# Two of three modulations summed by VectorE in SBUF, with TensorE adding the partitions once per round

**Profile.** One profiled execution on the slowest core, in us unless ns is written; L12 is line 12 of the kernel. 1 busy time (PEld: TensorE's weight loads), 2 busy tenths in 40 slices (PEclk: granted clock), 3 DMA queues, 4 the chain that ended last, 5 costly groups with the idle time before them and its releaser, 6 DMA issues.

```text
span 2645.8 us, 39599 instructions
## 1 busy us (share of the span) xinstructions
PE 2525.2 (95%) x16734; PEld 1442.2 (55%) x16734; DVE 1459.0 (55%) x2251; ACT 1038.0 (39%) x1665; POOL 725.8 (27%) x967
## 2 busy tenths in 40 slices
PE   6999998999999998899999999989999999999999
PEld 3566655555555586467654444745644435844444
DVE  4469865563332226788764433379976775533341
ACT  3457743333221114677543322243253224533230
POOL 0210000527777772310022000005354562011100
PEclk8999999999999999999999999999999999999999
DMA  6520023546542221310035542232212333323340
GB/s 242 176 79 17 2 67 126 172 162 203 187 148 84 88 81 51 89 33 12 29 101 191 181 138 96 87 95 72 93 59 75 108 105 106 85 81 96 106 149 32
DMA packets 205616, 271.43 MB, mean 103 GB/s; under 512 B 10047, under 2 KB 181438, under 8 KB 196222
## 3 DMA queue, kind: packets, MB, share of 16 engines
q1 hardware_dynamic: 199054, 247.05, 28.7%
q0 software_dynamic: 5280, 18.64, 1.9%
q10 hardware_dynamic: 1104, 3.21, 0.3%
HBM read 252.62 MB, written 10.49 MB: 99 GB/s over the span
## 4 chain that ended last, share of the span: by engine, by line
PE 76%; DVE 12%; ACT 6%; DMA 3%; issue 3%; SPq 1%; POOL 1%; DVEq 0%; POOLq 0%; ACTq 0%
PE PS L320 22%; PE PS L322 21%; PE PS L321 21%; PE PS L983 2%; PE PS L552 2%; DVE SM L1076 2%; DVE WB L299 2%; DVE AR L1082 1%; ACT WB L289 1%; DMA WS<-in_mlp_w 1%; ACT AR L1026 1%; DMA WS<-in_w_ada 1%; DVE X L1358 1%; DVE GT L1367 1%; DMA AR<-in_w_ada 1%
## 5 line engine op out<-in xcount | busy, mean ns | idle before, releaser
L320 PE MATMUL PS<-H,WB 128*128 128x512 bf16 (+1 forms) x1976 | 684.7, 347 | 19.7 <-DVE WB L299 9.1
L321 PE MATMUL PS<-H,WB 128*128 128x512 bf16 (+1 forms) x1976 | 683.6, 346 | 0.0
L322 PE MATMUL PS<-H,WB 128*128 128x512 bf16 (+1 forms) x1976 | 683.2, 346 | 0.0
L299 DVE TENSOR_TENSOR WB<-WS,WB 128x2048 bf16<-128x2048 f32 (+2 forms) x154 | 350.9, 2279 | 493.7 <-ACT WB L289 493.5
L289 ACT ACTIVATE WB<-WS 128x2048 bf16<-128x2048 f32 (+2 forms) x154 | 275.3, 1788 | 531.9 <-PE PS L322 295.4
L320 PE MATMUL PS<-AR,WB 128*128 128x512 bf16 (+1 forms) x1140 | 370.2, 325 | 5.4 <-DVE WB L299 4.5
L322 PE MATMUL PS<-AR,WB 128*128 128x512 bf16 (+1 forms) x1140 | 370.1, 325 | 0.0
L321 PE MATMUL PS<-AR,WB 128*128 128x512 bf16 (+1 forms) x1140 | 370.0, 325 | 0.0
L320 PEld LDWEIGHTS PS<-H,WB 128*128 128x128 bf16 x1976 | 194.1, 98 | 245.6 <-issue 56.2
L322 PEld LDWEIGHTS PS<-H,WB 128*128 128x128 bf16 x1976 | 194.4, 98 | 166.0 <-issue 1.9
L321 PEld LDWEIGHTS PS<-H,WB 128*128 128x128 bf16 x1976 | 194.4, 98 | 159.1 <-issue 4.9
(11 more groups left out here) (461 smaller groups left out, 4160.5 us busy)
## 6 DMA issues: line engine op xcount, KB each, us to landing
WS<-in_mlp_w SPq DMA_DIRECT2D x64, 1024.0 KB, 5.3
WS<-in_w_ada SPq DMA_DIRECT2D x40, 1024.0 KB, 5.0
WS<-in_w_in SPq DMA_DIRECT2D x26, 1024.0 KB, 5.0
WS<-in_ada_w SPq DMA_DIRECT2D x24, 1024.0 KB, 4.9
WS<-in_ffn_w_in SPq DMA_DIRECT2D x44, 512.0 KB, 4.9
WS<-in_ffn_w_out SPq DMA_DIRECT2D x10, 1024.0 KB, 5.0
AR<-in_w_ada SPq DMA_DIRECT2D x8, 1024.0 KB, 13.2
e_scratch<-EB POOLq DMA_DIRECT2D x16, 512.0 KB, 3.9
```

The lines of the kernel that those rows point to most:

```text
L299: e.tensor_tensor(lo, staged_as(i, lo), hi, SUB).then_inc(dv.sem, dv.mark(("lo", i)))
L320: e.matmul(out_, l[0], r[0], start=start, stop=False)
L321: e.matmul(out_, l[0], r[1], start=False, stop=False)
L322: return e.matmul(out_, l[1], r[0], start=False, stop=stop)
```

**Timings so far.**

| | before |
|---|---|
| time, median of 3 | 2648.69 us (2648.41 to 2652.8) |
| span of the profiled execution | 2645.8 us |
| TensorE matmul busy | 2525.2 us (95%) |
| VectorE busy | 1459.0 us (55%) |
| ScalarE busy | 1038.0 us (39%) |
| GpSimd busy | 725.8 us (27%) |
| chain that ended last | PE 76%, DVE 12%, ACT 6%, DMA 3%, POOL 1% |

**Reference program.**

```python
mod_lat = (silu_c @ w_ada[i] + b_ada[i])[:, None, :]      # w_ada[i]: 1024 x 6144
mod_ctx = silu_cc @ w_ada[i] + b_ada[i]
sh_a, sc_a, g_a, sh_m, sc_m, g_m = jnp.split(mod_lat, 6, axis=-1)
...
x = layer_norm(alpha * x + g_a * y_lat, ln_g[i, 0], ln_b[i, 0])
x = layer_norm(alpha * x + g_m * sq_relu_mlp(x * (1.0 + sc_m) + sh_m, mlp_w1[i], mlp_w2[i]), ...)
```

**Change tried.** The tiles of ada1 and ada2 are cut anew: 512 rows by 512 columns (as four blocks of 128 rows) in place of 128 rows by 2048 columns. VectorE multiplies each block by its per-partition weight from SIL and adds it to a running sum in a new f32 buffer ACC with four places of 512 columns. A round fills the four places: for the first 2048 columns of ada1 two places of columns for each of the two conditioning vectors (two rounds of four tiles, eight operations a tile), for the rest four places of columns for one vector (five rounds of eight tiles, four operations a tile). After a round TensorE adds up the 128 partitions with four matmuls against ones; copying, turning and adding the bias follow as before. The rounds lie in the stages `("w1", 0)` (rounds 0 and 1, one tile in each of units 2 to 9), `w20` (2 and 3), `("w1", 1)` (4 and 5) and `w21` (6). In `("w1", i)` VectorE takes the next ordinary tile one sum later. The descriptor scratch of GpSimd's DMAs is set to 8192.

```diff
+        ACC = sb("ACC", [128, 4, 512])
...
-        BESIDE = {"wo0": ([("ada0", t) for t in range(16, 24)], 2, 4, "side5"),
-                  ("w1", 0): ([("ada1", t) for t in range(24)] + [("ada2", t) for t in range(8)], 2, 4, "side"),
-                  ("w1", 1): ([("ada2", t) for t in range(8, 24)], 1, 2, "side")}
+        BESIDE = {"wo0": ([("ada0", t) for t in range(16, 24)], 2, 4, "side5")}
...
+        ROUNDS = [("ada1", 0, (0, 1), 2), ("ada1", 0, (2, 3), 2)] + [(name, g, (0, 1, 2, 3), 1) for name, g in (("ada1", 1), ("ada1", 2), ("ada2", 0), ("ada2", 1), ("ada2", 2))]
...
+        for t in range(8):
+            weighed_at(("w1", 0), 4 * (2 + t), t // 4, t % 4)
+            weighed_at("w20", (0, t // 2), 2, t)
+            weighed_at("w20", (2, t // 3), 3, t)
+            weighed_at(("w1", 1), 2 * (2 + t), 4, t)
+            weighed_at(("w1", 1), 2 * (10 + (t // 2 if t < 4 else t - 2)), 5, t)
+            weighed_at("w21", (1, t // 2), 6, t)
+        for r, stage, n in ((0, ("w1", 0), 23), (1, ("w1", 0), 39), (2, "w20", 4), (3, "w20", 8), (4, ("w1", 1), 19), (5, "w21", 0), (6, "w21", 4)):
+            SUMMED[stage, n], TURNED[stage, n + 1] = r, r
...
+        def weighed_dve(e, i):
+
+            r, t = round_of[i]
+            name, _, chunks, nv = ROUNDS[r]
+            pair = mods[name][2]
+            w = staged(i).rearrange("p (k n) -> p k n", n=512)
+            at_w[i % NS].wait_ge(e, i)
+            if t < 2 and r:
+                pe.wait_ge(e, ("summed", r - 1))
+            for x in range(4):
+                k = 4 * (t % 2) + x
+                for v in range(nv):
+                    y, s = ACC[:, v * len(chunks) + t // 2, :], SIL[:, pair, k, v:v + 1]
+                    if k == 0:
+                        e.tensor_scalar(y, w[:, x, :], s, None, MUL).then_inc(dv.sem, dv.mark(("weighed", r, t // 2, v, k)))
+                    else:
+                        dv.wait_ge(e, ("weighed", r, t // 2, v, k - 1))
+                        e.scalar_tensor_tensor(out=y, in0=w[:, x, :], scalar=s, in1=y, op0=MUL, op1=ADD).then_inc(dv.sem, dv.mark(("weighed", r, t // 2, v, k), ("weighed tile", i), ("weighed", r)))
+
+        def summed_pe(e, r, ring):
+
+            bank(e, ring, ("summed", r))
+            dv.wait_ge(e, ("weighed", r))
+            for q in range(4):
+                m = e.matmul(ps(bank_of["summed", r], 512, slice(32 * q, 32 * q + 32)), mat["ones"][:, 0:32], ACC[:, q, :], start=True, stop=True)
+            m.then_inc(pe.sem, pe.mark(("summed", r)))
...
-                low_halves(e, next_tiles(("w1", i), t))
+                low_halves(e, next_tiles(("w1", i), t) - (n % (2 * len(segs)) == 0))
...
-    nc = bacc.Bacc("TRN2", target_bir_lowering=False, num_devices=1)
+    nc = bacc.Bacc("TRN2", target_bir_lowering=False, num_devices=1, dynamic_dma_scratch_size=8192)
```

More of the change, by code:

```diff
@@ L252, in tile @@
                 tiles.append((src, nk, n, whole, sum(not t[3] and not t[5] for t in tiles), home))
-            if home:
+            if home or whole == "weighed":
                 return i
@@ L267, in load_tiles @@
                 if i >= NS:
-                    if tiles[i - NS][3]:
+                    if tiles[i - NS][3] == "weighed":
+                        dv.wait_ge(e, ("weighed tile", i - NS))
+                    elif tiles[i - NS][3]:
                         pe.wait_ge(e, ("w", i - NS))
@@ L294, in low_halves @@
                 nth["dve"] += 1
+                if tiles[i][3] == "weighed":
+                    weighed_dve(e, i)
                 if tiles[i][3]:
@@ L339, in sums @@
                     w, hi, lo = tile(e, (tag, i, c), src[k0 * 128:(k0 + nk) * 128, c0:c0 + nc_], nk, nc_, whole)
-                    if front and c == 0:
-                        front(e, i)
+                    if front:
+                        front(e, i, c)
                     for key, off, M in ms:
@@ L537, in build @@
         FIRST = [arena(6144 + t * 2048, 2048) for t in range(8)]
-        SETS = [(name, g) for name in ("ada0", "ada1", "ada2") for g in range(3)]
+        SETS = [("ada0", g) for g in range(3)]
         def ada_pe(e, name, t, ring="side"):
@@ L605, in beside_sum, with weighed_at @@
             return ts[unit * per + r] if name and r < per else None, (name, t // 8) if r == per and t % 8 == 7 else None
+        ROUNDS = [("ada1", 0, (0, 1), 2), ("ada1", 0, (2, 3), 2)] + [(name, g, (0, 1, 2, 3), 1) for name, g in (("ada1", 1), ("ada1", 2), ("ada2", 0), ("ada2", 1), ("ada2", 2))]
+        WEIGHED, SUMMED, TURNED = {}, {}, {}
+        round_of = {}
+        def weighed_at(stage, n, r, *ts):
+            WEIGHED.setdefault((stage, n), []).extend((r, t) for t in ts)
+        for t in range(8):
[5 more added lines that the diff above has]
+            weighed_at("w21", (1, t // 2), 6, t)
@@ new lines, in build, with weighed_pe @@
+        for r, stage, n in ((0, ("w1", 0), 23), (1, ("w1", 0), 39), (2, "w20", 4), (3, "w20", 8), (4, ("w1", 1), 19), (5, "w21", 0), (6, "w21", 4)):
+            SUMMED[stage, n], TURNED[stage, n + 1] = r, r
+        def weighed_pe(e, stage, n):
+            for r, t in WEIGHED.get((stage, n), ()):
+                name, g, chunks, _ = ROUNDS[r]
+                c0 = g * 2048 + chunks[t // 2] * 512
+                round_of[tile(e, (stage, "weighed", r, t), mods[name][0][t % 2 * 512:t % 2 * 512 + 512, c0:c0 + 512], 4, 512, "weighed")] = r, t
@@ new lines, in summed_pe, with summed_act @@
+        def summed_pe(e, r, ring):
[4 more added lines that the diff above has]
+            m.then_inc(pe.sem, pe.mark(("summed", r)))
+        def summed_act(e, r):
+            pe.wait_ge(e, ("summed", r), ("round turned", r - 1) if r else ("turned", "ada0", 2))
+            e.activation(MROWS, ps(bank_of["summed", r]), COPY).then_inc(ac.sem, ac.mark(("summed rows", r), ("free", ("summed", r))))
@@ new lines, in round_turn_pe, with round_dve @@
+        def round_turn_pe(e, r, ring):
+            bank(e, ring, ("round turned", r))
+            ac.wait_ge(e, ("summed rows", r))
+            for b in range(4):
+                m = e.transpose(at(("round turned", r), 128, b * 128), MROWS[:, b * 128:(b + 1) * 128], ident)
+            m.then_inc(pe.sem, pe.mark(("round turned", r)))
+        def round_dve(e, r):
+            name, g, chunks, nv = ROUNDS[r]
+            _, _, _, bias, dst = mods[name]
+            nc_, c0 = len(chunks), 16 * g + 4 * chunks[0]
+            pe.wait_ge(e, ("round turned", r))
+            dv.wait_ge(e, "biases")
+            for v in range(nv):
+                o = dst[:, c0:c0 + 4 * nc_, v].rearrange("p (j b) -> p j b", b=4)
+                x = at(("round turned", r), 512).rearrange("p (b j z) -> p j b z", b=4, z=32)[:, v * nc_:(v + 1) * nc_, :, 0]
+                y = bias[:, c0:c0 + 4 * nc_].rearrange("p (j b) -> p j b", b=4)
+                e.tensor_tensor(o, x, y, ADD).then_inc(dv.sem, dv.mark((name, "mods", g), ("free", ("round turned", r))))
@@ L612, in beside_pe @@
                 ada_turn_pe(e, *whole, BESIDE[stage][3])
+            weighed_pe(e, stage, n)
+            ring = "side" if stage[0] == "w1" else "dense"
+            if (stage, n) in SUMMED:
+                summed_pe(e, SUMMED[stage, n], ring)
+            if (stage, n) in TURNED:
+                round_turn_pe(e, TURNED[stage, n], ring)
         def beside_act(e, stage, n):
@@ L617, in beside_act @@
                 ada_act(e, tile_[0], tile_[1] // 8)
+            if (stage, n) in SUMMED:
+                summed_act(e, SUMMED[stage, n])
         def beside_dve(e, stage, n):
@@ L622, in beside_dve @@
                 ada_dve(e, *whole)
+            if (stage, n) in TURNED:
+                round_dve(e, TURNED[stage, n])
         MY = [arena(6144 + i * 512, 512) for i in range(6)]
@@ L711, in then, with front @@
                     ada_turn_pe(e, "ada0", 1, "side5")
-            def front(e, i):
+            def front(e, i, c):
                 for t in range(6 + 2 * i, 8 + 2 * i) if i else ():
@@ L1215, in then @@
                         two_tiles(i, n - 2 - (2 * i + 1) * ns)
-            linear(e, tag, src, OUT[:3], nks, rhs, segs, then, ring=ring)
+            linear(e, tag, src, OUT[:3], nks, rhs, segs, then, ring=ring, front=lambda e, i, c: weighed_pe(e, tag, (i, c)))
             c0, nc_, ms = OUT[3]
@@ L1380, in gains @@
                     A, B, AG, AB = (col(f"ln{y}{s}", 8) for y in range(4))
-                    dv.wait_ge(e, (f"ada{mod[0]}", "mods", 2))
+                    dv.wait_ge(e, (f"ada{mod[0]}", "mods", 2 * mod[1]))
                     for q, name in x_by(7, s):
```

**Outcome.** The edit cost 1.5% of the run time.

The kernel after takes 2688.4 us (median of 4, 2682.21 to 2694.92) against 2648.55 us of the kernel before on the same chip: a ratio of 1.0147, 95% interval 1.0135 to 1.0159. It is 39.9 us slower. The profiled execution took 2693.02 us, with a span of 2690.9 us.

The account below looks back on a forecast made before the run. The prediction took TensorE to bound the kernel where the change acts. Its terms summed as 2648.7 + 22 - 12 + 4, about 2662 us, taken as 2661 us, range 2630 to 2678.

Parts of the forecast that it names:

- ScalarE's first part sums behind the first MLP, later than before: End of the first MLP: part sums wait for GpSimd's tables until about 1018 us, 22 us later than before.
- TensorE's saving after them: After the first MLP's part sums, TensorE saves 16 - 3 - 1 = 12 us.
- new tiles crowding the staging buffers after them: After the first MLP's part sums, three tiles per chunk crowd two staging buffers, costing some 4 us of TensorE's saving.
- TensorE loses about 40 us of work: Modulations: 48 groups go, seven sums and one turn come; about 40 us less, some 28 before the first MLP ends.
- VectorE has room: VectorE gets 224 operations on 128x512 f32, about 0.68 us each, 150 us in all, and has room for them.
- less some 4 us where three tiles per chunk crowd the two staging buffers: After the first MLP's part sums, this crowding takes some 4 us off TensorE's 12 us saving.
- the tables take 40 us longer, and the part sums come 22 us later than before: First MLP: 65 us more VectorE work, at 0.6 us per us, delays GpSimd's tables 40 us, part sums 22 us.
- The rival named in the prediction: GpSimd slips between short VectorE operations, loses 10 us rather than 40; time ends near 2625 us; chance of faster 0.26.

**Why the prediction was wrong.**

The forecast was 2661 us, 12 us slower, in a range of 2630 to 2678 us; measured were 2688.4 us, 39.9 us slower. The side was right, its size and most of its reason were not. The forecast was a sum of three terms; the profiled executions (45.1 us apart) give each:

| term | forecast | measured |
|---|---|---|
| ScalarE's first part sums behind the first MLP, later than before | +22 us | +8.6 us |
| TensorE's saving after them | -12 us | -11.2 us (in the kernel without the new tiles) |
| new tiles crowding the staging buffers after them | +4 us | +47.7 us |

The third term is the miss, and the first, too large by 13 us, hid part of it.

**The main cause.** TensorE waits for the low halves of ordinary weight tiles: 73.1 us in the kernel after, 13.6 us before. The new tiles are held in the same two staging places until VectorE, which works in the order of the tiles, has multiplied them; an ordinary tile's load therefore begins late, and its 5 to 8 us, the high half's 1.9 and the low half's 2.3 us lie one after the other, in a turn longer than the 10.4 us that TensorE needs for one ordinary tile's work (a chunk). One such turn in the kernel after, in the second matmul of the second MLP, from the timelines of VectorE, the loads (SPq) and ScalarE:

```profile
1622.35 2.29 DVE L304 TENSOR_TENSOR WB<-WS,WB 128x2048 bf16<-128x2048 f32 x1 [3.85 <-ACT WB L292]
1624.56 0.48 DVE L651 TENSOR_SCALAR ACC<-WS,SIL 128x512 f32<-128x512 f32 x1
...
1627.43 0.37 SPq L278 DMA_DIRECT2D WS<-in_mlp_w  x1
...
1632.74 1.91 ACT L292 ACTIVATE WB<-WS 128x2048 bf16<-128x2048 f32 x1 [10.42 <-DMA WS<-in_mlp_w]
...
1634.68 2.29 DVE L304 TENSOR_TENSOR WB<-WS,WB 128x2048 bf16<-128x2048 f32 x1 [1.73 <-ACT WB L292]
```

Low half, then the weighed tile's four operations, and only then the next ordinary load; 12.3 us from low half to low half. With the 48 tiles neither loaded nor multiplied the kernel took 2604.1 us, so they cost 84.3 us. It shows itself stage by stage (a weighed tile is one that VectorE multiplies by the weights of SIL):

- Second matmul of the second MLP, 187.5 us against 165.8 without the tiles: two weighed tiles stand between ordinary ones, so the next ordinary load waits for the weighed tile, whose operations wait behind the ordinary low half: 12 to 13 us a turn. A quarter of the operations left 183.7 us, a quarter of the bytes 188.2 us, but the same tiles spread one to a chunk made it 169.2 us and the kernel 2675.0 us.
- First matmul of the second MLP, 184.6 us against 158.7: the change also put the low half of the next ordinary tile one sum later, behind 1.9 us of other VectorE work, and the turn became 11.75 us. With that order undone alone it was 170.4 us and the kernel took 2680.0 us. Without the weighed tiles the same order cost nothing (158.7 us).
- First matmul of the first MLP, 256.2 us against 239.9: VectorE's time itself, with 4.9 to 7.4 us of weighed operations in each of the first four units that have them, beside the making of the angles for the tables; a quarter of the operations gave 240.6 us.
- Second matmul of the first MLP, 270.7 us against 245.7: the wait behind GpSimd's tables (without their arithmetic it was 255.4 us), and two or three weighed tiles a chunk, which no run took apart here.

**The step "TensorE loses about 40 us of work" held.** Seven groups of 1.07 us came for 48 of 1.0 to 1.06 us; without the tiles the kernel is 44.5 us faster than before.

**The step "VectorE has room" failed.** The forecast gave 150 us for the 224 operations; VectorE was busy 163.8 us longer with the tiles than without. The busy time was guessed nearly right, but room read from a busy share is of no use when what VectorE does first holds up what TensorE waits for. A window of the kernel after in the first matmul of the first MLP (its us; busy us of TensorE, its weight loads, VectorE, ScalarE, GpSimd; granted clock, DMA share, GB/s) shows VectorE busy 18.31 us of 20 and TensorE 13.15:

```profile
520.00:540.00 20.00, 13.15 (x61) 6.44 (x60) 18.31 (x54) 2.93 (x7) 2.27 (x4) 0.74 0.35 106
```

**The step "less some 4 us where three tiles per chunk crowd the two staging buffers" failed most.** It had not worked out the turn of one place, and charged nothing in the second MLP's first matmul, with its one weighed tile beside each ordinary one and its later low half. The loss against the kernel without the tiles was 21.7 us in the second MLP's second matmul and 25.9 us in its first, 47.6 us where 4 had been allowed. This mis-sized term makes the miss.

**The step "the tables take 40 us longer, and the part sums come 22 us later than before" had the right mechanism and the wrong size.** The tables' 16 rows took 425.2 us in place of 407.0, 18.2 us more for 74.5 us more of VectorE's busy time, 0.24 us per us and not 0.6. The 0.6 came from comparing two stretches that differ in their loads too (192 and 86 GB/s); that this is why it was too high isn't shown. Nor is 0.24 a rate to go by: with a quarter of the operations VectorE was busy 55.8 us less beside the rows, and they took 423.3 us; with all operations and a quarter of the bytes, 416.5 us. The forecast also let the tables start 8 us sooner; they started 1.3 us later (at 576.8 us for 575.5), and 17.1 us sooner without the new tiles, 14.2 us with a quarter of their operations. The part sums came 8.6 us later than before, with a wait of 11.0 us. Taking the tables' arithmetic out alone gave 2681.7 us, 6.7 us less: that was no main cause. It hides other gains, though: with the early low halves as well the kernel took 2657.0 us, 31.4 us less where the two alone gave 8.4 and 6.7. The Trainium skill, SBUF — State Buffer, Who interferes with whom, says that a VectorE instruction with two inputs in SBUF contends with a GpSimd one that reads SBUF, and in its Summary: rules for kernel authors that the second to issue blocks until the first is done. This trace agrees: a GpSimd operation on 128x512 took 1.56 us undisturbed and 3.57 us where it met an ordinary low half on 128x2048, and the weighed operations (all but the first of each sum) took 816 ns on average beside the tables and 750 ns when the tables' arithmetic was gone. Beside the short weighed operations alone such a GpSimd operation took 1.64 to 1.91 us. So the short operations cost GpSimd far less than the low halves from which the forecast took its example.

**The rival named in the prediction**, GpSimd losing only 10 us and the time near 2625 us, was closer on GpSimd (18.2 us) and wrong in total, for the same reason: it had no term of the right size for the staging places. By the forecast's own terms it comes to about 2633 us (part sums at 988.5 us, 8 us sooner than before, then -12 + 4), not 2625.

**What stays open.** The kernel with early low halves and no table arithmetic is still at 2657.0 us (before: 2652.1 us on that chip). Its two second matmuls keep the order that the spread tiles cured in one of them; whether all cures together would bring the kernel under the one before was not tried. Why the two together gained twice the sum of each alone is shown in part only. The smaller descriptor scratch was not run by itself; it is in the kernel without the tiles too, which is 44.5 us faster than before where TensorE's work fell by 44.8 us, so little can hang on it.

**What to carry to other kernels.**

Work moved to an idle engine is paid for in the order of its queue: ask what stands behind it there, and whose buffer it holds. When new tiles share a ring of few places with tiles that the busy engine needs, write down the turn of one place (free, load, each step of processing, in the queue's order) and compare it with the time that the busy engine gives it, here 12.3 us against 10.4. Where several waits may hide each other, undo them together as well: 8.4 and 6.7 us alone were 31.4 us together.

**What the runs showed of the hardware.**

- The granted clock fell with the waits. In the kernel after, TensorE stood still for 6.85 us up to 534.4 us. The granted clock was 1.00 from 520 to 525 us, 0.50 from 530 to 535 (1.2 of 2.4 GHz) and 1.00 again from 540; the first matmuls of 128x512 after the wait took 0.61 to 0.63 us where they took 0.38 before:

```profile
534.38 0.61 PE L325 MATMUL PS<-H,WB 128*128 128x512 bf16 x1 [6.85 <-DVE WB L304]
534.78 0.63 PE L326 MATMUL PS<-H,WB 128*128 128x512 bf16 x1
```

  The mean granted clock went from 0.989 to 0.978, and the same 16410 matmuls were busy 19.9 us longer than in the kernel without the tiles (mean clock 0.988). So some 70 us more of waits came with a span 88.9 us longer.
- Of two loads of 1 MB issued 0.4 us apart the first landed after 5.2 us and the second after 7.7 us (with a quarter of the operations, at 1608.1 and 1608.5 us). The loads of 1 MB into the staging buffer took 5.1 to 5.4 us in the kernel after (medians by weight tensor).
- With a quarter of VectorE's operations the 16 table rows still took 423.3 us (425.2 with all), although GpSimd's busy time fell from 342.6 to 317.1 us: it waited 75.1 us for its stores to land, where it waited 51.6 us in the kernel after. The waits were shorter where fewer bytes were loaded: 46.5 us with a quarter of the bytes of the new tiles (rows 416.5 us), 43.6 us with none (rows 384.9 us). That the loads meeting the stores are the reason fits these numbers and was not tested by itself.
